# Transposing row tiles 8 to 15 by DMA instead of on TensorE

### Which function is being tuned?

```python
def rms_norm(x, g):
    xf = x.astype(jnp.float32)
    y = xf * lax.rsqrt(jnp.mean(xf * xf, axis=-1, keepdims=True) + EPS)
    return (y * g.astype(jnp.float32)).astype(x.dtype)

def mixer_sublayer(h, w_in, conv_w, gm_ln_g, gm_ln_b, gm_ws, gm_bs, w_out):
    proj = h @ w_in                                  # (B, S, 7*1024)
    gb, gc, xa, za, u, v, zb = jnp.split(...)
    a = gb * causal_depthwise_conv(gc * xa, conv_w)  # conv of width 3
    a = a * jax.nn.silu(za)
    bo = chunked_spatial_gating(jax.nn.gelu(u), jax.nn.gelu(v), gm_ln_g, gm_ln_b, gm_ws, gm_bs)
    bo = bo * jax.nn.silu(zb)
    return jnp.concatenate([a, bo], axis=-1) @ w_out

def reference(x, mem, ...):          # x (4, 4096, 1024), mem (4, 256, 1024), float32
    h = rms_norm(x, norm_mix_g)
    x = x + mixer_sublayer(h, w_in, ...)
    h = rms_norm(x, norm_x_g)
    m = rms_norm(mem, norm_mem_g)
    x = x + memory_cross_attention(h, m, w_q, w_kv, w_xo)
    return rms_norm(x, norm_final_g)
```

### What was edited?

Row tiles 8 to 15 are no longer transposed on TensorE and copied out of PSUM: after the normalisation SyncE issues one transposing DMA for each tile, from its `hn` slot to its columns of `hT`, each with a semaphore of its own. These transposing DMAs stand in SyncE's order between the loads of x tiles 12 to 15 and after those of mem. TensorE and VectorE wait for the DMA's semaphore where they waited for the copy or the transpose. Each of the eight rows of `hT` is 2064 elements long instead of 2050, and its tokens begin at element 16 instead of 2.

```diff
+H0 = 16
+HW = H0 + TOK
-ON_ACT = [1, 5, 9, 13]
-ON_DVE = [i for i in NORM if i not in ON_ACT]
+ON_DMA = list(range(8, 16))
+ON_ACT = [1, 5]
+ON_DVE = [i for i in NORM if i not in ON_ACT + ON_DMA]
+TPOS = {i: n + 1 for n, i in enumerate([i for i in NORM if i not in ON_DMA])}
...
-        regA = sb("regA", [128, 16400], BF16)
+        regA = sb("regA", [128, 8 * HW], BF16)
...
+            if i in ON_DMA:
+                return s_dh[i], 16
             return (s_hTa, ON_ACT.index(i) + 1) if i in ON_ACT else (s_hTd, ON_DVE.index(i) + 1)
...
                 pe_group(e, "gc", 1, tg)
-                pe_transpose(e, 4 * tg + 4)
                 pe_group(e, "xa", 1, tg)
-                pe_transpose(e, 4 * tg + 5)
                 pe_group(e, "gc", 2, tg)
-                pe_transpose(e, 4 * tg + 6)
                 pe_group(e, "xa", 2, tg)
-                pe_transpose(e, 4 * tg + 7)
...
-            act_back(e, 9)
...
-            act_back(e, 13)
...
-                if before:
-                    e.wait_ge(s_T, NPOS[before[-1]])
+                if before and before[-1] in ON_DMA:
+                    e.wait_ge(s_dh[before[-1]], 16)
+                elif before:
+                    e.wait_ge(s_T, TPOS[before[-1]])
...
             dve_hn(e, 10)
-            dve_back(e, 8)
             dve_y(e, 1, 1)
             dve_hn(e, 11)
-            dve_back(e, 10)
             dve_y(e, 2, 1)
-            dve_back(e, 11)
...
-            dve_back(e, 12)
...
-            dve_back(e, 14)
             dve_y(e, 2, 2)
-            dve_back(e, 15)
...
+        def sp_hT(e, i):
+
+            e.wait_ge(s_hn, NPOS[i])
+            e.dma_start_transpose(out=hT[:, :, H0 + i * 128:H0 + (i + 1) * 128], in_=hn[:, i % 4, :]).then_inc(s_dh[i], 16)
...
-            for i in range(4, 16):
+            for i in range(4, 12):
                 sp_x(e, i)
+
+            for i in range(12, 16):
+                sp_x(e, i)
+                sp_hT(e, i - 4)
             e.dma_start(out=convw[:], in_=convw_d).then_inc(s_convw, 16)
             e.dma_start(out=gmem[:], in_=gmem_d).then_inc(s_gmem, 16)
             for i in (17, 18):
                 sp_x(e, i)
+            for i in range(12, 16):
+                sp_hT(e, i)
```

More of the change, by code:

```diff
@@ L167, in build_program @@
         psT = {b: psf[b][:, :].bitcast(BF16) for b in range(4, 8)}
-        hT = regA[:, 0:16400].rearrange("p (k n) -> p k n", k=8)
+        hT = regA[:, :].rearrange("p (k n) -> p k n", k=8)
         wkv = wout[:, :, :].rearrange("p j n -> p (j n)").rearrange("p (k n) -> p k n", k=8)
@@ L225, in build_program @@
         assert ar.off <= late_end, (ar.off, late_end)
-        ar = Arena(regA, 16400)
+        ar = Arena(regA, 8 * HW)
         x1 = ar.alloc([NX1, 1024], F32)
@@ L267, in dst_of @@
             if i < 16:
-                return hT, 2 + i * 128, 0, 128
+                return hT, H0 + i * 128, 0, 128
             return mT, (i - 17) * 128, 0, 128
@@ L293, in build_program @@
         s_hTa, s_hTd = sem("hTa"), sem("hTd")
+        s_dh = {i: sem("dh%d" % i) for i in ON_DMA}
         s_mm = sem("mm")
@@ L343, in pe_transpose @@
             e.wait_ge(s_hn, NPOS[i])
-            before = [t for t in NORM[:NPOS[i] - 1] if t % 4 == i % 4]
+            before = [t for t in NORM[:NPOS[i] - 1] if t % 4 == i % 4 and t not in ON_DMA]
             if before:
@@ L368, in pe_group @@
             for k in range(8):
-                ins = e.matmul(out=ps[:, :], lhsT=wblk[:, slot, k, :], rhs=hT[:, k, 2 + tg * 512:2 + (tg + 1) * 512],
+                ins = e.matmul(out=ps[:, :], lhsT=wblk[:, slot, k, :], rhs=hT[:, k, H0 + tg * 512:H0 + (tg + 1) * 512],
                                start=(k == 0), stop=(k == 7))
@@ L383, in pe_piece @@
             ps = psf[GNO[kind, j, tg] % 3]
-            lo = 2 + (4 * tg + tt) * 128
+            lo = H0 + (4 * tg + tt) * 128
             for k in range(8):
@@ L405, in pe_halo @@
                 for k in range(8):
-                    ins = e.matmul(out=psf[3][:, off:off + 2], lhsT=wblk[:, slot, k, :], rhs=hT[:, k, 0:2],
+                    ins = e.matmul(out=psf[3][:, off:off + 2], lhsT=wblk[:, slot, k, :], rhs=hT[:, k, H0 - 2:H0],
                                    start=(k == 0), stop=(k == 7))
@@ L701, in act_back @@
             dst, lo, src, n = dst_of(i)
-            e.wait_ge(s_T, NPOS[i])
+            e.wait_ge(s_T, TPOS[i])
             pv = tbank(i).rearrange("p (k t) -> p k t", k=8)
@@ L843, in act_main @@
                 act_gc(e, j, 3)
-            e.wait_ge(s_hn, n_act(range(16)) + n_dve(range(16)))
+            e.wait_ge(s_hn, NPOS[15])
             e.wait_ge(s_sq, 17)
@@ L939, in dve_hnorm @@
             e.wait_ge(s_hg, 1)
-            e.tensor_tensor(out=hT[:, :, 0:2], in0=xhg, in1=hrs[:, :].unsqueeze(1).broadcast_to([128, 8, 2]),
+            e.tensor_tensor(out=hT[:, :, H0 - 2:H0], in0=xhg, in1=hrs[:, :].unsqueeze(1).broadcast_to([128, 8, 2]),
                             op=ALU.mult).then_inc(s_hh, 1)
```

### What does the profiler show before the change?

The page is one execution under the profiler, slowest core; times in us unless marked ns, Lnnn a source line. Parts: engine busy times, 40 slices in busy tenths (PEclk is TensorE's granted clock), DMA queues, the critical chain, the costliest instruction groups (busy, mean ns, idle before and its releaser), DMA issues.

```text
span 691.0 us, 11614 instructions; the slowest of 8 cores (687.0 to 691.0 us)
## 1 busy us (share of the span) xinstructions
PE 668.4 (97%) x3630; PEld 328.6 (48%) x3630; DVE 379.8 (55%) x841; ACT 283.4 (41%) x602; POOL 176.1 (25%) x266
## 2 busy tenths in 40 slices
PE   4799999999999999999999999999999999999995
PEld 2566444475444444554444444444444444444442
DVE  4466588541636537333447676674555555555555
ACT  4373343232322223222577777743343234323443
POOL 1000264330124123110256656650010101010101
PEclk9999999999999999999999999999999999999998
DMA  7980339870084930409092040063243445344413
GB/s 186 230 276 3 60 47 155 123 112 11 1 122 81 164 63 0 77 2 165 3 138 47 1 77 1 1 142 109 71 126 104 107 123 124 105 108 123 131 22 122
DMA packets 56958, 63.29 MB, mean 92 GB/s; under 512 B 33601, under 2 KB 39873, under 8 KB 56898
## 3 DMA queue, kind: packets, MB, share of 16 engines
q0 software_dynamic: 17632, 27.56, 26.2%
q1 hardware_dynamic: 39266, 34.98, 17.7%
HBM read 74.10 MB, written 8.39 MB: 119 GB/s over the span
## 4 chain that ended last, share of the span: by engine, by line
PE 92%; DMA 4%; issue 1%; DVE 1%; POOL 1%; SPq 0%; ACT 0%; POOLq 0%; DVEq 0%; ACTq 0%
PE ps L369 45%; PE ps L483 16%; PE ps L527 8%; PE ps L455 8%; PE ps L506 8%; DMA sb_mixT<-x 3%; PE ps L420 2%; DMA sb_regB<-w_in 1%; PE ps L386 1%; PE ps L442 1%; PE ps L434 1%; PE ps L469 1%; PE ps L350 1%; PE ps L406 0%; POOL sb_regB L1264 0%
## 5 line engine op out<-in xcount | busy, mean ns | idle before, releaser
L369 PE MATMUL ps<-sb_regA,sb_regB 128*128 128x512 bf16 x1488 | 335.6, 378 | 4.0 <-DMA sb_regB<-w_in 4.0
L369 PEld LDWEIGHTS ps<-sb_regA,sb_regB 128*128 128x128 bf16 x1488 | 141.7, 97 | 166.1 <-issue 5.1
L709 ACT ACTIVATE sb_regB<-ps 128x512 bf16<-128x512 f32 x112 | 66.7, 596 | 125.2 <-PE ps L369 99.7
L483 PE MATMUL ps<-sb_wout,sb_mixT 128*128 128x512 bf16 x512 | 113.1, 379 | 0.0
L483 PEld LDWEIGHTS ps<-sb_wout,sb_mixT 128*128 128x128 bf16 x512 | 50.0, 98 | 59.9
L709 ACT ACTIVATE sb_mixT<-ps 128x512 bf16<-128x512 f32 x64 | 38.2, 597 | 86.7 <-PE ps L369 86.7
L1250 POOL TENSOR_TENSOR sb_mixT<-sb_mixT,sb_regB 128x512 bf16<-128x512 bf16 x32 | 37.0, 1155 | 142.4 <-DVE sb_regB L990 128.0
L983 DVE SCALAR_TENSOR_TENSOR sb_regB<-sb_regB,sb_convw 128x512 bf16<-128x512 bf16 x56 | 57.9, 1033 | 5.8
L961 DVE TENSOR_TENSOR sb_regB<-ps,sb_regB 128x512 bf16<-128x512 f32 x28 | 19.3, 690 | 72.0 <-PE ps L369 70.4
L506 PE MATMUL ps<-sb_regB,sb_regA 128*128 128x512 bf16 x256 | 58.0, 379 | 0.0
L527 PE MATMUL ps<-sb_regB 128*128 128x512 bf16 x256 | 57.9, 379 | 0.0
(11 more groups left out here) (107 smaller groups left out, 624.9 us busy)
## 6 DMA issues: line engine op xcount, KB each, us to landing
sb_regB<-w_in POOLq DMA_DIRECT2D x48, 256.0 KB, 6.1
sb_mixT<-x SPq DMA_DIRECT2D x16, 512.0 KB, 7.5
sb_regA<-x SPq DMA_DIRECT2D x16, 512.0 KB, 4.3
out<-sb_regA SPq DMA_DIRECT2D x16, 512.0 KB, 2.7
sb_wout<-w_kv POOLq DMA_DIRECT2D x4, 1024.0 KB, 11.9
sb_wout<-w_out POOLq DMA_DIRECT2D x4, 1024.0 KB, 10.8
sb_wout<-w_qt POOLq DMA_DIRECT2D x1, 2048.0 KB, 18.1
sb_wout<-w_xo POOLq DMA_DIRECT2D x1, 2048.0 KB, 18.1
```

Of the source, the lines that this page charges most:

```text
L369: ins = e.matmul(out=ps[:, :], lhsT=wblk[:, slot, k, :], rhs=hT[:, k, 2 + tg * 512:2 + (tg + 1) * 512], start=(k == 0), stop=(k == 7))
L483: ins = e.matmul(out=psf[S1B[cg]][:, :], lhsT=mixT[:, jc, t * 128:(t + 1) * 128], rhs=wout[:, jc, cg * 512:(cg + 1) * 512], start=(n == 0) ...
L709: e.activation(out=out, in_=psf[n % 3][:, 0:width], func=func).then_inc(s_of[g[0]], 1)
```

### How fast was the old version?

| what | value |
| --- | --- |
| median of 3 runs | 692.59 us (692.04 to 693.04) |
| profiled execution, its own time | 692.55 us |
| its span, slowest of 8 cores | 691.0 us (cores 687.0 to 691.0) |
| busy PE, DVE, ACT, POOL | 668.4, 379.8, 283.4, 176.1 us |
| chain that ended last | PE 92%, DMA 4%, issue 1%, DVE 1%, POOL 1% |
| granted clock, slowest core | 0.994 of full speed |

### Faster or slower?

The edit cost 1.0% of the run time.

The changed kernel is slower: 699.75 us (median of 4 runs, 697.43 to 700.44) against 692.63 us, a ratio of 1.0104 (95% interval 1.0084 to 1.0124). The profiled execution took 700.01 us, with a span of 698.3 us on its slowest core.

The account below looks back on a forecast made before the run. TensorE was taken as the limit: -3.6 (transposes) + 2.1 (tile 11's stall) + 1.3 (tile 15's stall) + 0.9 (clock) = +0.7 us, so 693.3 us. The range was 690.8 to 697.0 us, held 8 times in 10.

Parts of the forecast that it names:

- TensorE bounds this place, and what shifts the first stage's end shifts the kernel's end: First stage: waits run through TensorE's matmuls and transposes almost without a gap, so its end moves the kernel's end equally.
- Eight transposes of 0.45 us are saved, 3.6 us: TensorE's chain: eight transposes at 0.45 us each are removed, -3.6 us.
- Tile 15's stall: TensorE waiting for tile 15: issue and landing take 5.7 to 6.9 us against about 4.8 us of other work, +1.3 us.
- Tile 11's landing: TensorE wants tile 11 at about 51.2 us; its DMA lands at 52.7 or 53.9 us or later, +2.1 us.
- the worst case: Strongest way to clearly slower: tile 11 lands behind the load of x at about 56 us, two clock falls, 697 us.
- most favourable case: Strongest way to not slower: both landings take 3.1 us, no clock falls; -3.6 + 1.5 + 0.9 = -1.2 us, 691.4 us.
- One fall of the clock: TensorE after a stall: eight matmuls take 2.60 us against 1.73 us at the later pace, +0.9 us for one fall.

### Why was the prediction wrong?

The prediction was 693.3 us, within 0.2% of before, with a range of 690.8 to 697.0 us and a chance of 0.35 for slower. Measured were 699.75 us against 692.63 us, 1.04% slower and outside the range.

The main cause: the change places three 512 KB loads of x (tiles 13 to 15) among the transposing DMAs of tiles 8 to 11, and while they are moved at the same time these transposes land late, so that TensorE stalls on tiles 9, 10 and 11 (5.29 us on the slowest core). With those loads cut to one row each (the kernel then leaves out the other rows of these tiles) and nothing else altered, the ratio to the kernel before fell from 1.0104 to 1.0006 (0.9988 to 1.0025), and the stretch of TensorE's work that contains the change, from the small matmuls of the halo sum to the long run of 168 matmuls, fell from 27.8 to 29.8 us to 23.2 to 23.5 us; before the change it was 24.1 us.

Point by point:

- *TensorE bounds this place, and what shifts the first stage's end shifts the kernel's end.* Right. The long unbroken run of matmuls behind it began 6.94 us later in the chain of the slowest core and took the same 36.26 us; the kernel's median rose by 7.1 us.
- *Eight transposes of 0.45 us are saved, 3.6 us.* Right in kind. With the loads cut down, 3.6 us less 2.4 us of waits left (1.4 for tile 11, 1.0 for tile 15) should shorten the stretch by 1.2 us; it shortened by 0.75 us (24.08 to 23.33 in the mean). Most of the 0.45 us between is a matter of reading: the profile shows a piece of eight 128-row matmuls as 0.61 us, but where nothing is awaited the next instruction starts 0.45 us behind it, so I estimate that each wait costs 0.16 us more than the idle time shown, 0.3 us for two waits.
- *Tile 15's stall is about 1.3 us.* Right in kind, a little large: 1.04 to 1.08 us on every core, behind a landing of 3.1 us. The prediction left open whether these 3.1 us begin only after the issue; they begin with it (issued from 69.98 us on, landed at 73.08 us).
- *Tile 11's landing gives one stall of about 2.1 us.* This is the step that failed. The 2.1 us came from landings of 3.1 us without a collision; the load just ahead of tile 11 entered only the worst case, and tiles 9 and 10 were treated as free. In fact the transposing DMAs of tiles 9, 10 and 11 each met a load: the slowest core waited 0.62, 3.01 and 1.66 us for them, 5.29 us. Their landings rose from 3.1 us to 4.8, 6.5 and 6.4 us there (4.7 to 6.6 us over the eight cores), and SyncE's issue of one, 1.24 us when quiet, took up to 2.7 us on that core. With the load traffic taken away 1.36 to 1.42 us were left, near the 1.5 us that the prediction gave for its most favourable case, so the mechanism without collisions was sized well; the collisions were left out.
- *One fall of the clock costs 0.9 us.* Too small. In the stalled stretch the granted clock averaged 0.55 over five microseconds on the slowest core, a mix of the 2.4 and 1.2 GHz levels; two pieces of eight matmuls took 1.01 us instead of 0.61 us and a group of eight 3.39 us instead of 1.89 us, together 2.3 us. It fell after TensorE had stood idle for most of 52.8 to 55.8 us. With the loads cut down the clock stayed up, so this cost is a consequence of the stalls.
- *The worst case is 697 us, with tile 11 behind one load.* It counted one collision where the diff's loop shows a load ahead of each of the four tiles, three of which were moved beside the transposing DMAs. That bound made the range too short.

What of the slowest core's rise of 6.94 us lies in the stretch is 5.69 us: -3.60 for the transposes, +5.29 and +1.04 for the waits, +2.3 for the clock, which leaves 0.7 us over; four waits at the 0.16 us estimated above make up 0.6 us of it. The other 1.25 us arose before it, where TensorE waits for its first blocks of w_in. There the cores scatter from run to run (the halo sum starts at 40.4 us in the mean before, 41.5 us in the changed kernel, and 41.7 us in a kernel with late loads and no transposing DMA that was not measurably slower); I do not charge it to the change, and did not test it.

Two explanations were tried and fell. Late loads alone, with all transposes on TensorE, gave a ratio of 1.0009 (0.9995 to 1.0024), so late x data is not the cause. The order of one queue is not the cause either: with the three loads issued from GpSimd's queue, released by the same normalisations, the ratio was 1.0123 (1.0103 to 1.0143). The Trainium skill, "DMA: Bandwidth & Descriptors", section "Issuing engines are not separate DMA queues", says that DMAs started by the scalar, sync or gpsimd engine run on the same 16 DMA engines and interleave. This case agrees: another queue did not shorten the waits; the stretch took 29.49 us in the mean against 28.98 us. What in particular is shared, the time of the DMA engines, a memory path, or the traffic of the other cores, whose loads were cut down as well, stays open.

Issuing the four loads of tiles 12 to 15 ahead of the transposes brought the ratio to 1.0034 (1.0017 to 1.0051): on cores whose last load was issued 1.2 us or more before the halo sum the stretch was 23.3 us, on cores where it was issued 2.4 and 4.4 us after it 28.2 and 27.7 us. That cores of one execution differ so much with their own loads speaks against the other cores' traffic as the main cause, but is not a test of it. Transposing only tiles 12 to 15 by DMA, with landings of 3.0 to 3.5 us, gave 0.9998 (0.9985 to 1.0012): that half of the change is neutral.

### What carries over to other kernels?

A transposing DMA that a busy TensorE waits for must be priced with the transfers that are moved beside it, on its own queue or another: 3.1 us when quiet were 4.7 to 6.6 us here next to 512 KB loads in the same queue, and up to 10.6 us next to loads in GpSimd's. When a diff interleaves such DMAs with loads in a loop, charge the collision once for each pass, and look at the DMA share of the very windows into which the loads move. What can be gained is small when the wait for issue and landing (1.0 and 1.4 us here) stands against transposes of 0.45 us each.

### What was not expected of the hardware?

- A queue of its own did not protect the transposing DMAs. With the loads on GpSimd's queue the median landing on the slowest core was 6.7 us and the longest 10.0 us; with the loads gone the median was 3.1 us.
- Quiet landings were very regular: 3.0 to 3.5 us for all four tiles on all eight cores where only tiles 12 to 15 went by DMA.
- SyncE's issue grew too: 1.76 and 2.74 us for the transposing DMAs of tiles 10 and 11 on the slowest core, against 1.24 us in the quiet last stage. Why is not shown; on all eight cores these two issues ended 0.7 to 1.2 us before the transposing DMA ahead of them had landed, so that DMA, and not a load, may be what holds them.
